# A decoder layer's two feed-forward parts: the tokens' factor of the norm moved from the input to the output of gate and up in all blocks

## The edit

The normed copy of the input (`xn`, `normed`, `lower`, `upper`) is gone, and `u_hi` and `u_lo` keep the input times the gains for all 22 blocks. `hidden` now multiplies the gate by `rstd` on VectorE before SiLU, and the product of SiLU and up by `rstd` after it, as `first_hidden` did. The third matmul of the sum of squares stands one step earlier in `first_gate_up`.

```diff
@@ first_gate_up
-                        if j == 0 and i in (0, 2, 4):
-                            norm(q, i // 2)
+                        if j == 0 and i in (0, 2, 3):
+                            norm(q, (i + 1) // 2)
@@ gate_up
-                            if normed is not None and j == 0:
-                                pe.wait_ge(u_ready, NORMED[normed] + KD * t + k + 1)
@@ ScalarE, first_hidden
                     A(h_hi[:, 0, c, tile(t)], h32[:, i % 2, 0:w], ACT.Copy).then_inc(h_hi_done, 1)
-                    if c == 1:
-                        upper(q, t)
@@ ScalarE, hidden
-                    act.wait_ge(gate_ready, 3 * f + (t + 1))
-                    if not (isinstance(f, int) and 3 * f + t < 2):
-                        act.wait_ge(h_mul, 3 * f + (t - 1))
-                    A(silu[:, b, 0:w], ps[:, t, 0:w], ACT.Silu).then_inc(silu_done, 1)
+                    act.wait_ge(r_applied, n_applied(f, t, part))
+                    A(silu[:, b, 0:w], silu[:, b, 0:w], ACT.Silu).then_inc(silu_done, 1)
@@ VectorE, first_hidden
                                     ALU.subtract).then_inc(h_ready, 1)
-                    if c == 1:
-                        normed(q, t)
@@ VectorE, hidden
+                    dve.wait_ge(gate_ready, 3 * f + (t + 1))
+                    dve.wait_ge(h_mul, 3 * f + (t - 1))
+                    V.tensor_tensor(silu[:, b, 0:w], ps[:, t, 0:w], rstd[:, tile(t)], ALU.mult).then_inc(r_applied, 1)
                     dve.wait_ge(up_ready, 3 * f + (t + 1))
                     dve.wait_ge(silu_done, 3 * f + (t + 1))
...
-                    V.tensor_tensor(h32[:, b, 0:w], ps[:, 3 + t, 0:w], silu[:, b, 0:w], ALU.mult).then_inc(h_mul, 1)
+                    V.tensor_tensor(h32[:, b, 0:w], ps[:, 3 + t, 0:w], silu[:, b, 0:w], ALU.mult).then_inc(r_applied, 1)
+                    dve.wait_ge(r_applied, n_applied(f, t, part) + 1)
+                    V.tensor_tensor(h32[:, b, 0:w], h32[:, b, 0:w], rstd[:, tile(t)], ALU.mult).then_inc(h_mul, 1)
                     if t == NT - 1 and between is not None:
                         between()
                     dve.wait_ge(h_hi_done, 3 * f + (t + 1))
```

More of the change, by code:

```diff
@@ L164, in build @@
         rstd = at(111488, "rstd", [P, TOK])
-        xn = at(99072, "xn", [P, 3, TW])
         cq = at(66048, "cq", [P, 2, TOK])
@@ L270, in build @@
         xn_done = sem("xn_done")
-        u_hi_done = sem("u_hi_done")
-        u_ready = sem("u_ready")
         raw_hi_done = sem("raw_hi_done")
@@ L410, in add_square, with n_applied @@
             V.tensor_tensor(acc_of[q][:, tile(t)], other, sq[:, e % 4, 0:w], ALU.add).then_inc(acc_done, 1)
[L412 to L417, removed]
         POOL_ADDS = [(2,), (0, 1, 2), (), (1, 2)]
-        NORMED = [0, None, 24, 48]
         FIRST = [(0, 0), (1, 0), (0, 1), (0, 2), (1, 1), (1, 2)]
-        N_R = 2 * 6
-        R_BASE = [0, N_R, N_R + 48]
+        N_R = 2 * 3 * NF
+        def n_applied(f, t, w):
+            return 6 * f + (2 * t + 48 * w + 1)
         def ss_bank(q, t):
@@ L689, in _ @@
             for t in range(NT):
-                sp.wait_ge(xn_done, NORMED[3] + KD * (t + 1))
+                sp.wait_ge(xn_done, KD * (t + 1))
                 sp.dma_start(io["yT"].rearrange("m p t -> p m t")[:, :, tile(t)], x[:, :, tile(t)]
@@ L819, in norm, with gate_up @@
                    ).then_inc(ss_ready, 1)
-            def gate_up(f, c, n, s, released, normed=None):
+            def gate_up(f, c, n, s, released):
                 pe.wait_ge(split_done, n + 2)
@@ L895, in ffn @@
                         n = 12 * i + (n0 + 4 + 6 * half)
-                        gate_up(4 * i + (f0 + 2 + 2 * half), 0, n, s, 2, normed=2 * w if i + half == 0 else None)
+                        gate_up(4 * i + (f0 + 2 + 2 * half), 0, n, s, 2)
                         gate_up(4 * i + (f0 + 3 + 2 * half), 1, n + 2, (s + 2) % 4, 2)
@@ L1475, in root @@
                   scale=1.0 / D).then_inc(std_done, 1)
[L1477 to L1482, removed]
             def norm(q, have):
@@ L1529, in first_hidden @@
                         root(q, t)
-                    act.wait_ge(r_applied, R_BASE[q] + 2 * i + 1)
+                    act.wait_ge(r_applied, n_applied(NF * (q // 2), i, q // 2))
                     A(silu[:, i % 2, 0:w], silu[:, i % 2, 0:w], ACT.Silu).then_inc(silu_done, 1)
@@ L1535, in first_hidden, with hidden @@
                     A(h_hi[:, 0, c, tile(t)], h32[:, i % 2, 0:w], ACT.Copy).then_inc(h_hi_done, 1)
-                    if c == 1:
-                        upper(q, t)
-            def hidden(f, c, par, p):
+            def hidden(f, c, par, p, part):
                 for t in range(NT):
@@ L1558, in ffn @@
                         for c in range(2):
-                            hidden(4 * i + (f0 + 2 + 2 * half + c), c, 1 - half, 2 * i + (p0 + 1 + half))
+                            hidden(4 * i + (f0 + 2 + 2 * half + c), c, 1 - half, 2 * i + (p0 + 1 + half), w)
             norm(0, lambda t, m: act.wait_ge(x_first_landed if t == 0 and m < KD // 2 else x_landed[t], 16))
@@ L1869, in normalize @@
             def normalize(q, t, m):
-                e = KD * t + m
                 if m == 0:
                     dve.wait_ge(r_done, 3 * q + t + 1)
[L1874 to L1877, removed]
+                V.scalar_tensor_tensor(x[:, m, tile(t)], x[:, m, tile(t)], gains[:, G_NORM[q] + m:G_NORM[q] + m + 1],
                                        rstd[:, tile(t)], ALU.mult, ALU.mult).then_inc(xn_done, 1)
[L1880 to L1885, removed]
             def last_norm(before):
@@ L1928, in first_hidden @@
                                     ).then_inc(r_applied, 1)
-                    dve.wait_ge(r_applied, R_BASE[q] + 2 * i + 2)
+                    dve.wait_ge(r_applied, n_applied(NF * (q // 2), i, q // 2) + 1)
                     V.tensor_tensor(h32[:, i % 2, 0:w], h32[:, i % 2, 0:w], rstd[:, tile(t)], ALU.mult
@@ L1934, in first_hidden, with hidden @@
                                     ALU.subtract).then_inc(h_ready, 1)
-                    if c == 1:
-                        normed(q, t)
-            def hidden(f, c, par, between=None):
+            def hidden(f, c, par, part, between=None):
                 for t in range(NT):
@@ L1941, in hidden @@
                     w = TILES[t][1]
+                    dve.wait_ge(gate_ready, 3 * f + (t + 1))
+                    dve.wait_ge(h_mul, 3 * f + (t - 1))
+                    V.tensor_tensor(silu[:, b, 0:w], ps[:, t, 0:w], rstd[:, tile(t)], ALU.mult).then_inc(r_applied, 1)
                     dve.wait_ge(up_ready, 3 * f + (t + 1))
                     dve.wait_ge(silu_done, 3 * f + (t + 1))
-                    if not (isinstance(f, int) and 3 * f + t < 2):
-                        dve.wait_ge(h_ready, 3 * f + (t - 1))
-                    V.tensor_tensor(h32[:, b, 0:w], ps[:, 3 + t, 0:w], silu[:, b, 0:w], ALU.mult).then_inc(h_mul, 1)
+                    dve.wait_ge(h_ready, 3 * f + (t - 1))
+                    V.tensor_tensor(h32[:, b, 0:w], ps[:, 3 + t, 0:w], silu[:, b, 0:w], ALU.mult).then_inc(r_applied, 1)
+                    dve.wait_ge(r_applied, n_applied(f, t, part) + 1)
+                    V.tensor_tensor(h32[:, b, 0:w], h32[:, b, 0:w], rstd[:, tile(t)], ALU.mult).then_inc(h_mul, 1)
                     if t == NT - 1 and between is not None:
@@ L1967, in ffn @@
                         p = 2 * i + (p0 + half)
-                        hidden(4 * i + (f0 + 2 + 2 * half), 0, 1 - half)
-                        hidden(4 * i + (f0 + 3 + 2 * half), 1, 1 - half, lambda: add_down_block(p, 0, 0, 0))
+                        hidden(4 * i + (f0 + 2 + 2 * half), 0, 1 - half, w)
+                        hidden(4 * i + (f0 + 3 + 2 * half), 1, 1 - half, w,
+                               lambda: add_down_block(p, 0, 0, 0))
                         add_down(p)
```

## The computation

```python
def rmsnorm(x, g):
    xf = x.astype(jnp.float32)
    y = xf * lax.rsqrt(jnp.mean(xf * xf, axis=-1, keepdims=True) + RMS_EPS)
    return (y * g.astype(jnp.float32)).astype(x.dtype)

def decoder_layer(x, pos, lp, attend):
    h = x + 0.5 * swiglu(rmsnorm(x, lp['norm_ffn1']), lp['ffn1_w_gate'], lp['ffn1_w_up'], lp['ffn1_w_down'])
    ...
    h = h + 0.5 * swiglu(rmsnorm(h, lp['norm_ffn2']), lp['ffn2_w_gate'], lp['ffn2_w_up'], lp['ffn2_w_down'])
    return h, state
```

## Baseline

| what | before |
|---|---|
| time, median of 3 runs | 2589.28 us (2589.19 to 2590.55) |
| the profiled execution's own time | 2590.66 us |
| its span | 2588.8 us |
| mean granted TensorE clock | 0.985 |
| TensorE busy | 2481.4 us (96%) |
| VectorE busy | 1113.7 us (43%) |
| ScalarE busy | 575.6 us (22%) |
| GpSimd busy | 875.3 us (34%) |

### Its profile

How to read it: one execution, slowest core, us unless ns; L and a number is a source line. 1 busy time by engine, 2 the same in 40 slices (tenths; PEclk the granted TensorE clock), 3 DMA queues, 4 the chain that set the end, 5 groups by cost and what they waited for, 6 DMA issues and landing times. The chain is left out here.

```text
span 2588.8 us, 40644 instructions
## 1 busy us (share of the span) xinstructions
PE 2481.4 (96%) x16119; PEld 2357.5 (91%) x16119; DVE 1113.7 (43%) x1940; ACT 575.6 (22%) x1328; POOL 875.3 (34%) x444
## 2 busy tenths in 40 slices
PE   6999999999999999999999889899999999999996
PEld 6899999999999998999765567899899999999996
DVE  7523232323236764311566455655832223222226
ACT  6300000000014441211555335113400000000002
POOL 2234443333445642433000111343243333334432
PEclk9999999999999999999999899999999999999998
DMA  5122212222223332421211354552112211111111
GB/s 183 56 72 87 79 64 87 71 94 72 78 81 129 135 113 100 148 94 72 73 44 44 96 210 158 176 174 73 66 68 73 87 41 49 50 49 49 41 41 66
DMA packets 85312, 229.45 MB, mean 89 GB/s; under 512 B 8890, under 2 KB 47331, under 8 KB 84035
## 3 DMA queue, kind: packets, MB, share of 16 engines
q1 hardware_dynamic: 79066, 207.90, 23.5%
q10 hardware_dynamic: 6088, 19.23, 1.9%
HBM read 196.69 MB, written 74.39 MB: 105 GB/s over the span
## 5 line engine op out<-in xcount | busy, mean ns | idle before, releaser
L803 PE MATMUL ps<-u_hi,w_hi 128*128 128x352 f32 (+1 forms) x2880 | 930.2, 323 | 30.8 <-DVE w_lo L1858 12.9
L804 PE MATMUL ps<-u_lo,w_hi 128*128 128x352 f32 (+1 forms) x2880 | 922.4, 320 | 0.0
L805 PE MATMUL ps<-u_hi,w_lo 128*128 128x352 f32 (+1 forms) x2880 | 920.4, 320 | 0.0
L706 POOL TENSOR_TENSOR w_hi<-raw,zero 128x1024 fp32r<-128x1024 f32 x178 | 340.7, 1914 | 1295.3 <-PE ps L803 1120.7
L803 PEld LDWEIGHTS ps<-u_hi,w_hi 128*128 128x128 f32 x2880 | 543.4, 189 | 39.5 <-DVE w_lo L1858 12.9
L804 PEld LDWEIGHTS ps<-u_lo,w_hi 128*128 128x128 f32 x2880 | 543.8, 189 | 0.9
L805 PEld LDWEIGHTS ps<-u_hi,w_lo 128*128 128x128 f32 x2880 | 543.2, 189 | 0.0
L709 POOL TENSOR_TENSOR w_lo<-raw,w_hi 128x1024 fp32r<-128x1024 f32 x178 | 436.6, 2453 | 14.0
L1955 DVE SCALAR_TENSOR_TENSOR x<-ps,x 128x352 f32<-128x352 f32 (+1 forms) x528 | 270.8, 515 | 211.2 <-PE ps L805 211.0
L1946 DVE TENSOR_TENSOR h<-ps,silu 128x352 f32<-128x352 f32 (+1 forms) x120 | 62.0, 516 | 679.5 <-PE ps L805 679.2
L803 PE MATMUL ps<-h_hi,w_hi 128*128 128x352 f32 (+1 forms) x1056 | 341.9, 324 | 5.1 <-DVE x L1955 2.5
(11 more groups left out here) (289 smaller groups left out, 2692.3 us busy)
## 6 DMA issues: line engine op xcount, KB each, us to landing
raw<-in_wstream SPq DMA_DIRECT2D x186, 512.0 KB, 3.3
out_win_out<-in_cache_win SPq DMA_DIRECT2D x23, 1424.0 KB
latn<-in_cache_mla SPq DMA_DIRECT2D x128, 80.0 KB, 1.8
scratch_gates<-stage ACTq DMA_DIRECT2D x16, 516.0 KB, 2.6
out_win_out<-in_cache_win SPq DMA_DIRECT2D x7, 1168.0 KB
kv_d<-in_cache_win SPq DMA_DIRECT2D x24, 256.0 KB, 7.4
sgt<-scratch_gates SPq DMA_DIRECT2D x16, 352.0 KB, 3.8
scratch_x_mid<-x SPq DMA_DIRECT2D x1, 4128.0 KB, 21.2
```

The costliest lines, as they stand in the source:

```text
L706: nc.gpsimd.tensor_tensor(hi, raw[:, s % RAW], zero[:].to_broadcast([P, UW]), ALU.add).then_inc(w_hi_done, 1)
L803: a = mm(out, wh, xh, start=start, stop=False)
L804: mm(out, wh, xl, start=False, stop=False)
L805: return a, mm(out, wl, xh, start=False, stop=stop)
```

## Timing with the edit

The edit cost 1.5% of the run time.

| what | before | after |
|---|---|---|
| time, median | 2589.54 us (2589.19 to 2590.55) | 2627.72 us (2627.37 to 2630.25) |
| the profiled execution's own time | 2590.66 us | 2630.25 us |
| its span | 2588.8 us | 2628.4 us |
| mean granted TensorE clock | 0.985 | 0.981 |
| TensorE busy | 2481.4 us | 2492.6 us |

The changed kernel is slower: the ratio of its time to the time before is 1.0151, with an interval from 1.0138 to 1.0163. That is 38 us.

What follows compares the result with a forecast made beforehand. The prediction took TensorE to bound the kernel, busy 688.5 of 690 us from 110 to 800 us. Its sum was 2589.3 - 24 + 53 = 2618 us, called 2620 with a little for the clock, range 2592 to 2652.

Steps and rivals of the forecast that it cites:

- 24 us back from the removed norm: Around 50 to 100 and 1840 to 1880 us, TensorE loses 19 and 6 us; 24 us of it expected back.
- two stops in each down stage: At each down stage's start, held product and h_lo delay the first two adds: 1.1 and 1.5 us, 53 us in 20.
- a clock that may fall in these gaps: In the gaps of the 20 down stages, a little extra for the clock: the sum 2618 us was called 2620.
- the gate's product: In each tile of the later blocks, the gate times the factor reads PSUM and has slack of several microseconds.
- The rival, 2571 us: Down stages: product costs 0.5 us between GpSimd's operations, TensorE loses 0.3 us a stage, 6 in all; faster by over 0.2%: 0.14.

## Looking back

### Why the prediction was right, and which of its terms were off

The change made the kernel 38 us slower (2627.7 us against 2589.5), and the forecast was 31 us slower, 2620 us, with a range from 2592 to 2652. The direction and the mechanism were right.

The main cause is a single added operation at the wrong place and time. Between the last up of a pair of blocks and the first residual add of the down stage, VectorE now multiplies h by the tokens' factor, from SBUF to SBUF, just when GpSimd begins to split the next weights. The product waits until GpSimd's operation ends and takes 1.92 us instead of 0.50; it pushes the subtraction to `h_lo` into the second split, where that takes 2.04 us. Both delay the adds that free the two PSUM banks which TensorE uses in turn, and TensorE's waits for the adds rose from 2.5 to 51.7 us. Putting just this product into the old kernel, 20 times, made it 67 us slower (2654.4 against 2587.1 us). With all added work kept but the splits started about 2.9 us later, the kernel took 2559.6 us, and with the factor moved onto the SiLU, where VectorE has time, 2560.6 us, both against 2587.1 us before.

Point by point:

- The forecast expected 24 us back from the removed norm. It is worth 26 us by the kernel that has the removal and no meeting of product and split (2560.6 against 2587.1 us). It was sized by the matmuls missing in the two stretches where that norm was made, 50 to 100 us and 1840 to 1880 us, and this was sound: 193 became 320 and 213 became 256, 27 us at 0.159 us each.
- The forecast expected two stops in each down stage, 1.1 and 1.5 us. They are listed with 1.04 and 1.41 us, and the time from the last product of one pair of blocks to that of the next grew by 2.5 us where the clock held. Twenty of them are 50 us, against a forecast of 53. One thing that the forecast left out is that the old kernel already lost 0.37 us there, behind its `h_lo` held to 1.05 us: with the splits begun later in the old kernel, that time fell from 68.30 to 67.93 us.
- The forecast allowed 2 us for a clock that may fall in these gaps; it gave no working for it. This is the term that was mis-sized. The granted clock fell to half in 11 of the 20 down stages, in one of them for twice as long, against one fall before, and each fall cost 1.5 us (72.4 us from one pair of blocks to the next instead of 70.9), about 17 us. The sum with the terms as the two traces show them is -27 + 50 + 17 = 40 us, and the spans differ by 39.6. That the forecast of 31 us came so near is in part luck: it had the cost of the stops 3 us too high and the gain from the norm 3 us too low, which made up for 6 of the 15 us that it missed in the clock.
- The forecast held that the gate's product, which reads PSUM, is free. It is: none of its 120 operations took over 0.53 us, and the kernel with the factor on the SiLU still has them all and has 2.7 us of waits for the adds in all.
- The rival, 2571 us, was that GpSimd would let VectorE in between its operations so that the product cost its bare 0.5 us. GpSimd does let one operation in between two of its own, but only after the whole of the running one, 1.9 or 2.5 us, and the next one meets the same again.

Not settled: why the clock fell in 11 of the 20 down stages and not in the others, whose two stops are as long.

### What to carry to other kernels

Price a VectorE operation with two inputs in SBUF not by its 0.5 us but by the GpSimd operation that can be running when it starts (here it became 1.92 us), and look whether anything waits for it. Where TensorE is busy throughout and has two PSUM banks in turn, as here, the first add that frees one has almost no slack: one operation ahead of it, at 20 places, cost 67 us, and the removed norm saved 26. Before giving the change up, move either side: the product to where VectorE waits anyhow or to an operand in PSUM, or the other engine's start behind the critical operations.

### What the runs showed of the hardware that was not expected

- After two short stops of TensorE, 1.04 and 1.41 us with 1.2 us of matmuls between them, its granted clock fell from 2.4 to 1.2 GHz in some cases: in 11 of 20 down stages of the changed kernel, for 3.4 us each and once for 6.8, and in 9 of 20 of the kernel before with the 20 products added. Without the stops no down stage had a fall at that place.
- A stop of about the length of one matmul record (0.31 us) hardly shows among the listed waits. In the kernel before, 0.37 us were lost in each of 20 down stages, 7 us in all, while only 0.2 us of such waits are listed from 110 to 800 us. The distance between the starts of matmuls (0.45 us instead of 0.15), or the time from one pair of blocks to the next, showed it. With the splits begun later the kernel won 4.3 us of that.
- The hold is not one-sided. In the changed kernel, GpSimd's second `w_hi` in the down stage that begins near 324 us started at 328.53, while the held subtraction to `h_lo` was finishing, and took 2.15 us, against 1.89 us for the first; its `w_lo` took 2.50 us where it began behind a held product and 2.40 us in the later half of the stage, where VectorE only made adds that read PSUM.
